# One store instead of two for each pair of experts' outputs

## The chip, the cores and the metric

The program runs on one core of one Trainium2 chip. The time is device microseconds of one execution of the whole program; before the change it is 3434.81 us (median of 3 runs, 3434.14 to 3435.31). The trace is of one execution: from its first to its last instruction it spans 3431.3 us, and that execution's own time is 3434.14 us.

## The reference

Two transformer blocks over 512 tokens of width 1024, all in float32. The first block ends in a hierarchical mixture of experts, which is the only part that the change touches: each token picks one of 8 groups and 2 of its 8 experts, and each of the 64 experts applies a gated two-layer network to the tokens routed to it.

```python
def hierarchical_moe(x2, w_group, b_group, w_expert, b_expert, w1, w3, w2):
    ...
    e_w, e_idx = lax.top_k(jax.nn.softmax(sel_logits, axis=-1), MOE_TOP_K)
    ...
    def expert_block(args):
        xb, e = args
        hid = jax.nn.silu(xb @ w1[e]) * (xb @ w3[e])
        return hid @ w2[e]

    y_slots = lax.map(expert_block, (x_slots, blk_eid)).reshape(n_blocks * MOE_BLOCK, D)
    y_assign = y_slots[dest].astype(jnp.float32) * s_gate[:, None]
    return jax.ops.segment_sum(y_assign, s_tok, num_segments=T).astype(x2.dtype)
```

w1 and w3 of an expert are 1024 x 512, w2 is 512 x 1024: 2 MiB each, 384 MiB for all 64 experts, and each is read once.

## The kernel before, in words

The expert stage gives each expert 32 rows ("slots"), so 64 x 32 rows of 1024 floats, which go to a tensor `y_slots` in device memory; further slots serve experts with more than 32 tokens, in a branch that this input does not take. After the stage GpSimd gathers each token's two rows from `y_slots` (L2502).

The stage works on 32 pairs of experts, 4 pairs to a pass of an outer loop of 8 passes. The engines run freely against each other, tied by semaphores:

- SyncE (`sp_moe`, `load_expert` L1060) streams the weights into 8 buffers of 2 MiB, 6 loads a pair (w1, w3, w1, w3, w2, w2). A load is 128 rows of 16 KiB. It waits until the matmuls that read its buffer have ended (`up_done` for w1 and w3, `down_done` for w2).
- TensorE (`pe_moe`, `pair`): 64 matmuls of w1 and w3 for both experts (L1145), every second pair 64 small ones that gather the tokens of the next four experts (L1130), then, with the hidden values back, four transposes (L1154) and 32 matmuls of w2 (L1164). These write one bank of 128 partitions: partitions 0 to 63 hold columns 0 to 511 of the two experts' 64 rows, partitions 64 to 127 columns 512 to 1023.
- VectorE (`dve_moe`): the product of the hidden values (L1397), then the copy of that bank to the buffer `yo[pr]` (L1402), where `pr` is 0 and 1 in turn. The copy waits on `y_sent0` or `y_sent1` until the store of two pairs before has landed. The next pair's L1397 stands behind it in VectorE's order.
- ScalarE (`act_moe`): Silu (L1233), copies (L1225, L1237), and last the store of the pair's output to `y_slots`. It waits for the copy, and the Silu of the next pair stands behind it.

ScalarE's stores and SyncE's loads are issued into queues of their own (q10 and q1 in the profile), and the 16 DMA engines of the core serve both.

Of the kernel before, what the change touches and what calls it, by code (L numbers as in the profile page):

```python
# [767 lines left out]
def spread(x, n):  # L768

    return x.rearrange("q (p k) -> q p k", k=n)  # L770


def by_place(x, n):

    return x.rearrange("q (k p) -> q p k", k=n)
# [210 lines left out]
CAP = 32  # L986
# [51 lines left out]
NGRP = NE // 4  # L1038
# [172 lines left out]
def act_moe(act, m, G, banks, y_slots):  # L1211
    turned = banks[2][:, :].rearrange("p (f c) -> p f c", f=FF // P)
    act.wait_ge(G["r_exp_in"], 1)
    act.activation(m.r8[1], m.r8[0], ACT.Exp).then_inc(G["r_exp"], 1)
    act.wait_ge(G["r_exp_in"], 2)
    act.activation(m.r1[3], m.r1[2], ACT.Exp).then_inc(G["r_exp"], 1)

    act.sem_inc(G["y_sent0"], 32)
    act.sem_inc(G["y_sent1"], 32)
    act.sem_inc(G["ov_sent"], 16)  # L1220

    def xt_copy(n):
        for d in range(2):
            act.wait_ge(G["gather_done"], n + d + 1)
            act.activation(m.xt[:, 4 * d:4 * d + 4, :],  # L1225
                           banks[5 + d][:, :].rearrange("p (a c) -> p a c", a=4), ACT.Copy)\
               .then_inc(G["xt_ready"], 1)

    def experts(i, last):
        for pp in range(4):  # L1230
            h, pr = pp // 2, pp % 2
            act.wait_ge(G["up_done"], 4 * i + pp + 1)
            act.activation(m.hs[64:128, :], banks[pr][0:64, :], ACT.Silu).then_inc(G["hs_ready"], 1)  # L1233
            if pr and not (last and h):
                xt_copy(4 * i + 2 * h + 2)
            act.wait_ge(G["ht_turned"], 4 * i + pp + 1)
            act.activation(m.ht, turned[:, :, 0:2 * CAP], ACT.Copy).then_inc(G["ht_ready"], 1)  # L1237
            act.wait_ge(G["yo_ready"], 4 * i + pp + 3)
            rows = y_slots[bass.ds(8 * CAP * i + 2 * CAP * pp, 2 * CAP), :]
            for half in range(2):  # L1240
                act.dma_start(rows[:, 512 * half:512 * half + 512], m.yo[pr][64 * half:64 * half + 64, :])\
                   .then_inc(G[f"y_sent{pr}"], 16)

    xt_copy(0)
    with act.Fori(0, NIT - 1) as i:
        experts(i, False)
    experts(NIT - 1, True)
    act.wait_ge(G["y_sent0"], 32 * NGRP + 32)
    act.wait_ge(G["y_sent1"], 32 * NGRP + 32)
    act.wait_ge(G["routed"], 1)  # L1250
    n = act.value_load(m.misc_i[0:1, 1:2], min_val=0, max_val=MORE - 1)
    with act.If(n > 0):
        with act.Fori(0, n) as j:
            act.wait_ge(G["ov_gathered"], j + 1)
            act.activation(m.xt[:, :, 0:CAP],
                           banks[5][:, 0:KT * CAP].rearrange("p (a c) -> p a c", a=KT), ACT.Copy)\
               .then_inc(G["ov_xt"], 1)
            act.wait_ge(G["ov_up"], j + 1)
            act.activation(m.hs[64:64 + CAP, :], banks[0][0:CAP, :], ACT.Silu).then_inc(G["ov_hs"], 1)
            act.wait_ge(G["ov_turned"], j + 1)  # L1260
            act.activation(m.ht[:, :, 0:CAP],
                           turned[:, :, 0:CAP], ACT.Copy)\
               .then_inc(G["ov_ht"], 1)
            act.wait_ge(G["ov_y"], j + 1)
            act.dma_start(y_slots[bass.ds(CAP * (j + MAIN), CAP), :].rearrange("s (h c) -> h s c", h=2),
                          m.yo[0][0:64, :]).then_inc(G["ov_sent"], 16)
            act.wait_ge(G["ov_sent"], 16 * j + 32)
# [8 lines left out]
def dve_moe(dve, m, G, banks):  # L1276
# [32 lines left out]
    pr = m.prod.rearrange("p t (g j) -> p t g j", g=NG)  # L1309
# [57 lines left out]
    def picks(width, n0):  # L1367

        io = m.iota[:, 0:width].unsqueeze(1).broadcast_to([P, T, width])
        for k, g in enumerate((m.G1, m.G)):  # L1370
            dve.tensor_tensor(g[:, :, 0:width], io,
                              m.yrel[:, k, :].unsqueeze(2).broadcast_to([P, T, width]),
                              ALU.is_equal).then_inc(G["g_step"], 1)
        dve.wait_ge(G["g_step"], n0 + 2)
# [9 lines left out]
    def experts(i, last):  # L1384
        for h in range(2):
            g = 2 * i + h
            dve.wait_ge(G["g_ready"], g + 1)
            dve.tensor_scalar(m.yrel, m.yrel, -float(P), None, ALU.add).then_inc(G["g_step"], 1)
            dve.wait_ge(G["g_step"], 3 * g + 3)
            if not (last and h):  # L1390
                dve.wait_ge(G["gather_done"], 2 * g + 2)
                picks(P, 3 * g + 3)
                dve.tensor_tensor(m.G, m.G, m.G1, ALU.add).then_inc(G["g_ready"], 1)
            for pr in range(2):
                n = 4 * i + 2 * h + pr
                dve.wait_ge(G["hs_ready"], n + 1)
                dve.tensor_tensor(by_place(m.hid[0:64, :], FF // P), spread(banks[pr][64:128, :], FF // P),  # L1397
                                  spread(m.hs[64:128, :], FF // P), ALU.mult)\
                   .then_inc(G["hid_ready"], 1)
                dve.wait_ge(G["down_done"], n + 1)  # L1400
                dve.wait_ge(G[f"y_sent{pr}"], 32 * g + 32)
                dve.tensor_copy(m.yo[pr], banks[3 + pr][:, :]).then_inc(G["yo_ready"], 1)  # L1402

    dve.wait_ge(G["zeroed"], 1)
    with dve.Fori(0, NIT - 1) as i:
        experts(i, False)
    experts(NIT - 1, True)
    dve.wait_ge(G["routed"], 1)
    n = dve.value_load(m.misc_i[0:1, 1:2], min_val=0, max_val=MORE - 1)
    with dve.If(n > 0):  # L1410
        dve.wait_ge(G["gather_done"], 2 * NGRP)
        dve.wait_ge(G["y_sent0"], 32 * NGRP + 32)
        dve.sem_inc(G["ov_step"], 1)
        with dve.Fori(0, n) as j:
            dve.wait_ge(G["ov_step"], j + 1)
            picks(CAP, 3 * NGRP + 2 * j)
            dve.tensor_tensor(m.G[:, :, 0:CAP], m.G[:, :, 0:CAP], m.G1[:, :, 0:CAP], ALU.add)\
               .then_inc(G["ov_g"], 1)
            dve.tensor_scalar(m.yrel, m.yrel, -float(CAP), None, ALU.add).then_inc(G["ov_step"], 1)
            dve.wait_ge(G["ov_hs"], j + 1)  # L1420
            dve.tensor_tensor(by_place(m.hid[0:CAP, :], FF // P),
                              spread(banks[0][64:64 + CAP, :], FF // P),
                              spread(m.hs[64:64 + CAP, :], FF // P), ALU.mult).then_inc(G["ov_hid"], 1)
            dve.wait_ge(G["ov_down"], j + 2)
            dve.wait_ge(G["ov_sent"], 16 * j + 16)
            dve.tensor_copy(m.yo[0][0:64, :], banks[3][0:64, :]).then_inc(G["ov_y"], 1)


def moe_block(nc, m, G, banks, A, eb_dram, y_slots, cleared):

    with nc.Block() as block:

        @block.sync
        def _(sp):
            sp_moe(sp, m, G, A, eb_dram)

        @block.tensor
        def _(pe):
            pe_moe(pe, m, G, banks)

        @block.scalar
        def _(act):
            act_moe(act, m, G, banks, y_slots)

        @block.gpsimd
        def _(pool):
            pool_moe(pool, m, G, cleared)

        @block.vector
        def _(dve):  # L1450
            dve_moe(dve, m, G, banks)
# [1242 lines left out]
```

## Time and profile before

| | |
|---|---|
| time, median of 3 runs | 3434.81 us |
| the profiled execution: its time, its span | 3434.14 us, 3431.3 us |
| expert stage, first to last L1145 | 962.5 to 1893.1 us |
| TensorE busy over the span | 2873.5 us (84%) |
| bytes moved | 590.79 MB, 172 GB/s over the span |
| in the expert stage | 428 GB/s |

In the page of the profile, part 2 cuts the span into 40 slices of 85.8 us; the digit in the line "DMA" is the busy share of the 16 DMA engines in tenths. Part 3 and its counterpart for a stretch list the queues: packets, bytes, and the time that those packets took as a share of 16 engines over that stretch. A packet there is one row that is moved, or one 4-byte write that tells a semaphore that an engine is through with its part.

### The profile page before, as it was taken

Reading aid. Unit: us, or ns where it says so; the run is one execution under the profiler, and the core shown is the slowest. Engines: PE = TensorE matmul, PEld = TensorE weight load, DVE = VectorE, ACT = ScalarE, POOL = GpSimd, SP = SyncE. Lnnn points to the kernel's source line nnn. Section 1 sums busy time; section 2 is a strip of 40 time slices with the busy share of each in tenths; the row PEclk is TensorE's granted clock in tenths of the full one; section 3 lists DMA queues with packets and bytes.
Section 4 is the critical chain, followed back from the end, with each engine's and each line's share of the span. In section 5 each row is a group of like instructions: output and inputs, shape, how many; then the busy total and the mean of one; then the engine's idle time right before and its main releaser. Section 6 shows DMA issues by size and latency. Waiting matters only on the chain. (4 is left out here: it accounts for less than half of the span.)

```text
span 3431.3 us, 28269 instructions
## 1 busy us (share of the span) xinstructions
PE 2873.5 (84%) x11588; PEld 1555.2 (45%) x11588; DVE 653.9 (19%) x1741; ACT 462.8 (13%) x1050; POOL 257.5 (8%) x247
## 2 busy tenths in 40 slices
PE   6999999998665556565554599999999999999998
PEld 5888766544632222232222364444444655444443
DVE  1222222101310001001000323321210214221102
ACT  1222232110100000000000213110000222100000
POOL 1101023200000000000000400110000200200000
PEclk9999999999887878778787798999999998999999
DMA  6222211122579999999999521022221211222220
GB/s 198 60 68 68 63 55 43 62 86 74 198 299 428 428 428 428 428 429 428 428 428 427 181 76 62 30 77 87 89 74 55 83 38 61 66 81 86 74 74 37
DMA packets 196307, 590.79 MB, mean 172 GB/s; under 512 B 17522, under 2 KB 145650, under 8 KB 171506
## 3 DMA queue, kind: packets, MB, share of 16 engines
q1 hardware_dynamic: 188898, 572.66, 43.1%
q10 hardware_dynamic: 5120, 8.39, 0.7%
q0 software_dynamic: 2192, 8.39, 0.6%
q8 instruction: 67, 1.10, 0.1%
q14 instruction: 30, 0.25, 0.0%
HBM read 572.57 MB, written 16.84 MB: 172 GB/s over the span
## 5 line engine op out<-in xcount | busy, mean ns | idle before, releaser
L2388 PE MATMUL bank<-arena 128*128 128x512 f32 (+2 forms) x1472 | 607.2, 575 | 9.1 <-DVE arena L1753 9.1
L1145 PE MATMUL bank<-arena 128*32 128x512 f32 x2048 | 291.8, 732 | 352.2 <-DMA arena<-in_moe_w 351.2
L355 PE MATMUL bank<-arena 128*128 128x384 f32 x1280 | 434.2, 492 | 14.6 <-DMA arena<-in_w_in 14.6
L2388 PEld LDWEIGHTS bank<-arena 128*128 128x128 f32 x1472 | 275.2, 191 | 339.2 <-issue 328.4
L355 PEld LDWEIGHTS bank<-arena 128*128 128x128 f32 x1280 | 299.1, 239 | 120.6 <-DMA arena<-in_w_in 14.8
L1145 PEld LDWEIGHTS bank<-arena 128*32 128x32 f32 x2048 | 80.8, 131 | 562.5 <-issue 562.5
L2397 PE MATMUL bank<-arena 128*128 128x512 f32 x704 | 303.2, 592 | 0.0
L1868 PE MATMUL bank<-arena 128*128 128x512 f32 (+3 forms) x736 | 251.4, 500 | 0.0
L2397 PEld LDWEIGHTS bank<-arena 128*128 128x128 f32 x704 | 133.1, 189 | 168.4 <-issue 168.4
L1868 PEld LDWEIGHTS bank<-arena 128*128 128x128 f32 x736 | 138.6, 190 | 102.0 <-issue 70.1
L1397 DVE TENSOR_TENSOR arena<-bank,arena 64x512 f32<-64x512 f32 x32 | 33.4, 1044 | 606.0 <-ACT arena L1233 606.0
L1130 PE MATMUL bank<-arena 128*128 128x128 f32 x1024 | 121.4, 280 | 16.3 <-DVE arena L1377 16.3
L1164 PE MATMUL bank<-arena 128*32 128x512 f32 x1024 | 119.5, 607 | 17.3 <-ACT arena L1237 17.3
L1130 PEld LDWEIGHTS bank<-arena 128*128 128x128 f32 x1024 | 118.3, 195 | 29.1 <-DVE arena L1377 16.5
L1233 ACT ACTIVATE arena<-bank 64x512 f32<-64x512 f32 x32 | 18.9, 592 | 718.6 <-PE bank L1145 718.6
L2439 DVE TENSOR_SCALAR arena<-arena 128x512 f32<-128x512 f32 x44 | 26.8, 609 | 456.3 <-ACT arena L2425 456.3
L2055 PE MATMUL bank<-arena 128*128 128x512 f32 x256 | 111.6, 592 | 1.4 <-ACT arena L2154 1.4
L351 PE MATMUL bank<-arena 128*128 128x512 f32 x256 | 110.9, 593 | 0.0
L2425 ACT ACTIVATE arena<-bank 128x512 f32<-128x512 f32 x44 | 26.3, 599 | 522.9 <-PE bank L2388 522.9
L1775 DVE SCALAR_TENSOR_TENSOR arena<-arena,bank 128x512 f32<-128x512 f32 x32 | 21.8, 687 | 356.4 <-PE bank L2397 270.0
L552 DVE TENSOR_TENSOR arena<-bank,arena 128x256 f32<-128x256 f32 x64 | 27.2, 426 | 324.7 <-PE bank L355 324.7
L1787 POOL TENSOR_TENSOR arena<-arena 128x1 f32<-128x1 f32 x20 | 13.0, 650 | 1006.3 <-DVE arena L1765 1006.3
(309 smaller groups left out, 2383.5 us busy)
## 6 DMA issues: line engine op xcount, KB each, us to landing
arena<-in_moe_w SPq DMA_DIRECT2D x192, 2048.0 KB, 24.5
arena<-in_w_up SPq DMA_DIRECT2D x44, 1024.0 KB, 7.8
arena<-in_w_in SPq DMA_DIRECT2D x52, 512.0 KB, 6.2
arena<-in_w_down SPq DMA_DIRECT2D x10, 2048.0 KB, 7.8
arena<-in_w_in SPq DMA_DIRECT2D x12, 1024.0 KB, 5.2
y_slots<-arena ACTq DMA_DIRECT2D x64, 128.0 KB, 8.2
arena<-in_w_in SPq DMA_DIRECT2D x4, 2048.0 KB, 10.1
arena<-in_w_out SPq DMA_DIRECT2D x4, 2048.0 KB, 8.5
```

The costliest lines, as they stand in the source:

```text
L351: ins = pe.matmul(banks[s % 2][:, :], w[:, k, tile(b)], m.aT[:, k, :], start=(k == 0), stop=(k == KT - 1))
L355: ins = pe.matmul(banks[s % 2][:, 0:CW], rows, w[:, k, :], start=(k == 0), stop=(k == KT - 1))
L552: dve.tensor_tensor(m.ra[n % 2], x, cos, ALU.mult)
L1130: ins = pe.matmul(banks[5 + d // 4][:, tile(d % 4)], m.hn[:, t, tile(d)], m.G[:, t, :], start=(t == 0), stop=(t == T - 1))
L1145: ins = pe.matmul(banks[pr][q:q + CAP, :], m.xt[:, k, c:c + CAP], up_view(m, slots[2 * e2 + up])[:, k, :], start=(k == 0), stop=(k == KT - 1))
L1164: ins = pe.matmul(banks[3 + pr][q:q + CAP, :], m.ht[:, f, CAP * e2:CAP * e2 + CAP], down_view(m, slots[4 + e2])[:, f, 512 * half:512 * hal ...
L1397: dve.tensor_tensor(by_place(m.hid[0:64, :], FF // P), spread(banks[pr][64:128, :], FF // P), spread(m.hs[64:128, :], FF // P), ALU.mult)\
L1868: ins = pe.matmul(out, a, b, start=(i == 0), stop=(i == len(terms) - 1))
L2055: ins = pe.matmul(row_banks(banks, 2 * l + 1, t)[half][:, :], m.mixT[:, k, tile(t)], slot_view(m, i)[:, k, :], start=(first and k == ks[0] ...
L2388: ins = pe.matmul(banks[2 * (j % 2) + half][:, part], w[:, k, c0:c0 + P], m.aT[:, k, part], start=(k == 0), stop=(k == KT - 1))
L2397: ins = pe.matmul(banks[2 * t + half][:, :], m.hidT[:, k, tile(t)], v[:, k % 4, 512 * half:512 * half + 512], start=(k == 0), stop=(k == N ...
L2439: own.do(dve.tensor_scalar(gc, gp[:, 0:S], m.wf[:, j, 0:1], m.wf[:, j, 3:4], ALU.mult, ALU.add))
```

## The change

The two stores of a pair, one for each half of the columns, become one. The old ones each took 64 partitions of `yo[pr]` to 64 rows of 512 columns. The new one takes all 128 partitions, and describes the same bytes of `y_slots` by three nested counts: 2 halves, 64 rows, 512 columns. The rows themselves stay pieces of 2 KiB. Each store still adds 16 to its semaphore, so every count of 32 becomes 16.

```diff
@@ act_moe
-    act.sem_inc(G["y_sent0"], 32)
-    act.sem_inc(G["y_sent1"], 32)
+    act.sem_inc(G["y_sent0"], 16)
+    act.sem_inc(G["y_sent1"], 16)
...
             act.wait_ge(G["yo_ready"], 4 * i + pp + 3)
-            rows = y_slots[bass.ds(8 * CAP * i + 2 * CAP * pp, 2 * CAP), :]
-            for half in range(2):
-                act.dma_start(rows[:, 512 * half:512 * half + 512], m.yo[pr][64 * half:64 * half + 64, :])\
-                   .then_inc(G[f"y_sent{pr}"], 16)
+            act.dma_start(y_slots[bass.ds(8 * CAP * i + 2 * CAP * pp, 2 * CAP), :]
+                          .rearrange("r (h c) -> h r c", h=2), m.yo[pr])\
+               .then_inc(G[f"y_sent{pr}"], 16)
...
-    act.wait_ge(G["y_sent0"], 32 * NGRP + 32)
-    act.wait_ge(G["y_sent1"], 32 * NGRP + 32)
+    act.wait_ge(G["y_sent0"], 16 * NGRP + 16)
+    act.wait_ge(G["y_sent1"], 16 * NGRP + 16)
@@ dve_moe
-                dve.wait_ge(G[f"y_sent{pr}"], 32 * g + 32)
+                dve.wait_ge(G[f"y_sent{pr}"], 16 * g + 16)
                 dve.tensor_copy(m.yo[pr], banks[3 + pr][:, :]).then_inc(G["yo_ready"], 1)
...
-        dve.wait_ge(G["y_sent0"], 32 * NGRP + 32)
+        dve.wait_ge(G["y_sent0"], 16 * NGRP + 16)
```

In ScalarE's order, the first two pairs of the loop's body read as follows before. `bank` is TensorE's output, `arena` the on-chip memory, and the shape behind a DMA is the nested counts of what it writes.

```order
L1233 ACTIVATE arena<-bank 64x512
L1237 ACTIVATE arena<-bank 128x256
L1238 REGISTER_ALU
L1241 ISA
L1241 DMA y_slots<-arena 64x512
L1241 ISA
L1241 DMA y_slots<-arena 64x512
L1232 REGISTER_ALU
```

And after the change, from the same place:

```order
L1233 ACTIVATE arena<-bank 64x512
L1237 ACTIVATE arena<-bank 128x256
L1238 REGISTER_ALU
L1239 ISA
L1239 DMA y_slots<-arena 2x64x512
L1232 REGISTER_ALU
```

One DMA and one address instruction are gone from each pair, and the DMA that stays has an outermost count of 2 where its two forerunners had 64. Nothing else moves on any engine.

## Rows read from the trace of the kernel before

**Rows 1.** The page, part 2: DMA share and GB/s in 40 slices.

```profile
DMA  6222211122579999999999521022221211222220
GB/s 198 60 68 68 63 55 43 62 86 74 198 299 428 428 428 428 428 429 428 428 428 427 181 76 62 30 77 87 89 74 55 83 38 61 66 81 86 74 74 37
```

**Rows 2.** Groups by line, 983.2:1884.36: busy us, mean ns, idle before, releaser.

```profile
L1145 PE MATMUL bank<-arena 128*32 128x512 f32 x1921 | 276.4, 737 | 351.2 <-DMA arena<-in_moe_w 351.2
L1164 PE MATMUL bank<-arena 128*32 128x512 f32 x960 | 112.2, 608 | 16.3 <-ACT arena L1237 16.3
...
L1397 DVE TENSOR_TENSOR arena<-bank,arena 64x512 f32<-64x512 f32 x30 | 31.4, 1045 | 575.5 <-ACT arena L1233 575.5
...
L1402 DVE COPY arena<-bank 128x512 f32<-128x512 f32 x30 | 20.8, 693 | 232.9 <-PE bank L1164 232.9
...
L1233 ACT ACTIVATE arena<-bank 64x512 f32<-64x512 f32 x30 | 17.7, 592 | 684.8 <-PE bank L1145 684.8
```

**Rows 3.** Timeline, TensorE: L1145 of the second and of the last pair.

```profile
983.20 9.38 PE L1145 MATMUL bank<-arena 128*32 128x512 f32 x64 [7.06 <-DMA arena<-in_moe_w]
...
1884.36 9.36 PE L1145 MATMUL bank<-arena 128*32 128x512 f32 x64 [14.46 <-DMA arena<-in_moe_w]
```

**Rows 4.** DMA queues and issues, 983.2:1884.36: packets, MB, share; KB, us to landing.

```profile
q1 hardware_dynamic: 25934, 377.73, 98.4%
q10 hardware_dynamic: 4901, 8.01, 2.3%
...
arena<-in_moe_w SPq DMA_DIRECT2D x178, 2048.0 KB, 24.5
y_slots<-arena ACTq DMA_DIRECT2D x60, 128.0 KB, 8.9
```

**Rows 5.** The page, part 3, queue q10 over the whole span.

```profile
q10 hardware_dynamic: 5120, 8.39, 0.7%
```

**Rows 6.** DMA queues and issues, 950:955.3: one store of 32 rows, 4 bytes each.

```profile
q1 hardware_dynamic: 48, 0.00, 0.4%
...
further_experts<-arena SPq DMA_DIRECT2D x1, 0.1 KB, 3.1
```

**Rows 7.** The same, 955.3:960: one load of one row, 128 bytes.

```profile
q1 hardware_dynamic: 2, 0.00, 0.0%
...
arena<-further_experts SPq DMA_DIRECT2D x1, 0.1 KB
```

**Rows 8.** The same, 1900:1904.5: the last pair's two stores, alone.

```profile
q10 hardware_dynamic: 160, 0.26, 26.8%
...
y_slots<-arena ACTq DMA_DIRECT2D x2, 128.0 KB, 2.3
```

**Rows 9.** Timeline, one pair in the middle, and the next pair's Silu.

```profile
1421.44 3.64 PE L1164 MATMUL bank<-arena 128*32 128x512 f32 x32 [0.53 <-ACT arena L1237]
...
1425.14 0.69 DVE L1402 COPY arena<-bank 128x512 f32<-128x512 f32 x1 [10.27 <-PE bank L1164]
...
1426.01 1.13 ACTq L1241 DMA_DIRECT2D y_slots<-arena  x2
...
1443.44 0.59 ACT L1233 ACTIVATE arena<-bank 64x512 f32<-64x512 f32 x1 [14.69 <-PE bank L1145]
```

**Rows 10.** Timeline, the end of the stage.

```profile
1870.69 1.12 ACTq L1241 DMA_DIRECT2D y_slots<-arena  x2
...
1901.06 1.12 ACTq L1241 DMA_DIRECT2D y_slots<-arena  x2
1905.20 0.34 SPq L2452 DMA_DIRECT2D arena<-in_norm_final_w  x1
...
1905.97 1.13 POOL L2502 DMA_INDIRECT arena<-y_slots,arena  x1 [993.43 <-POOLq L1431]
```

**Rows 11.** Instructions on `y_slots`, whole span: count, ns min/median/max, first and last start.

```profile
L1241 ACTq DMA_DIRECT2D y_slots<-arena x64: 473/482/615, 977.2 to 1901.6; - x64
```

**Rows 12.** The stream: us, busy of PE, PEld, DVE, ACT, POOL, clock, DMA share, GB/s.

```profile
983.20:1884.36 901.16, 514.03 (x3961) 226.05 (x3961) 82.60 (x117) 53.34 (x96) 0.00 (x0) 0.80 1.01 428
```

## The prediction

> **What bounds the kernel now.** I read the page's slices first: for ten slices, the expert stage, the 16 DMA engines stand at 9 tenths or more and move 428 GB/s [rows 1]. Then the groups by line in that stage: TensorE's w1/w3 matmuls (L1145) sit idle 351.2 us, all of it until weights arrive, while Silu and the product in turn wait only for TensorE, and the copy to `yo` only for the w2 matmuls [rows 2]. So the weight stream sets the pace. L1145 of the second pair starts at 983.20, of the last at 1884.36 [rows 3]; in between lie 1921 matmuls of 64 a pair [rows 2], 30 pairs, so a pair takes 901.16 / 30 = 30.04 us.
>
> What fills those 30.04 us on one DMA engine follows from the queues in the same stretch [rows 4]. The weights' queue took 98.4% of 16 x 901.16 = 14,419 us, which is 14,188 us, for 377.73 MB, which is 23,055 rows of 16 KiB: 615 ns a row. The stores' queue took 2.3%, 332 us, for 8.01 MB or 3911 rows of 2 KiB: 85 ns a row (2.3 is rounded, so 83 to 87); the 4-byte packets are counted in and small. A load of 128 rows gives each of 16 engines 8, so 6 loads are 48 x 0.615 = 29.5 us; the two stores add 8 rows, 0.68 us. Together 30.2 us against 30.04 measured: every engine is full, and all are equally full.
>
> **How many engines a transfer uses.** The engines' end reports can be counted. Over the program, the stores' queue has 5120 packets [rows 5]; 64 stores of 64 rows are 4096 of them, and the other 1024 are 16 for each store: 16 engines worked on it. The 32-row store elsewhere shows 48 packets, 32 rows and 16 reports [rows 6]. But the load of a single row shows 2 packets, one row and one report [rows 7]: it ran on one engine. The number of engines thus follows from how a transfer's outermost count can be dealt out. The new store has 128 on the on-chip side and 2 as the outermost count in `y_slots`. No transfer before the change has sides that differ so. If the outermost count of both sides must be dealt out evenly, 2 engines do the whole store, 64 rows each.
>
> The Trainium skill has this as a rule: in "DMA: Bandwidth & Descriptors", section "Why a DMA increments its semaphore by 16 and not by 1", a hardware-issued DMA takes the largest number of engines up to 16 that divides the slowest dimension of both sides, which for 128 and 2 is 2, and they are the lowest-numbered ones. The trace agrees on the number for 64, for 32 and for 1 [rows 5 to 7]; which engines they are it does not tell.
>
> **The sum, for two engines.** A pair then costs each of these two engines 64 rows x 85 ns = 5.44 us for the store instead of 0.68, which is 4.76 us more: 29.5 + 5.4 = 34.9 us instead of 30.2. The other 14 have 0.68 us less, which is worth nothing, since a load has landed only when all its 16 parts have.
>
> - Stream: 31 of the 32 stores are issued before the last pair's compute (the 31st at 1870.69, the last at 1901.06 [rows 10]), 31 x 4.76 = 148 us. Not all of it delays the last weights: rows of the last stores before it can still be queued behind them and go out while TensorE works on the last pair (1884.36 to 1901.06, 16.7 us, [rows 3, 10]). I take off 60 rows, about one store, 5 us: 143 us.
> - Tail: the last pair's two stores alone took 26.8% of 16 x 4.5 = 19.3 us for 128 rows, 151 ns a row, and landed in 2.3 us [rows 8]. The gather waits for them: it starts at 1905.97 [rows 10]. By 64 rows in place of 8 the tail grows by 56 x 85 ns = 4.8 us to 56 x 151 ns = 8.5 us, less the half microsecond of the issue that is gone (482 ns, [rows 11]): between 4 and 8, I take 4, since many rows in a row overlap better than eight.
> - Issues: 32 fewer of 482 ns on ScalarE are 15 us of an engine that waits 684.8 us for TensorE in this stage [rows 2, 11]. Worth 0 where the weights set the pace. The 960 reports fewer (1024 become 64), 4 bytes each, I count at nothing too.
>
> In all +147 us. The span goes from 3431.3 to 3578 us, and with the 2.8 us around it to 3581; the three runs' median lies 0.7 us over the profiled one, so I say 3582 us.
>
> **The added wait, and who stands behind it.** In the stream a store lands after 8.9 us, alone after 2.3 [rows 4, 8]. The 6.6 us between are about ten times 615 ns, for the 8 rows and 2 reports an engine has: each goes out behind one row of weights, the queues taking turns. A store of 64 rows then needs 64 x 0.70 = 45 us and some 2 to land. `yo[pr]` is wanted again after two pairs, 70 us, so the first stores are in time. But a pair brings only 48 weight rows, and 64 store rows want 64 turns, so the stores fall back by 16 turns less what they catch up, some 10 us a pair. After about three more pairs the copy (L1402) waits for `y_sent`; behind it stand the next product on VectorE and the next Silu on ScalarE, for which there are 18 us of slack (copy at 1425.14, next Silu at 1443.44, [rows 9]). Then TensorE, and with it the release of weight buffers, is held back, until the weights' queue on the two engines runs empty and store rows go one after another. In this the two engines are never idle, since store rows are queued all the while; that is why I charge the work, 34.9 us a pair, and nothing for the stall. The bound above: rows not covered by weight rows may cost 151 ns in place of 85. For 16 of 64 rows a pair that is 1.1 us, 31 times 33 us; for all 64, 31 x (9.66 - 0.68) = 278 us in all. Below: at the weights' own rate, 2 KiB is 77 ns, and 31 x 56 x 77 ns = 134 us with a tail of 4.
>
> **Rivals.**
>
> - Sixteen engines after all (the store is dealt out by its 128 on-chip rows or by merged counts). For it: the same bytes in the same 2 KiB rows as before, and the two old stores did use 16. Against: the one-row load shows that the hardware does not spread whatever comes. Then work per engine is 8 rows as before and only the issue goes: the tail gains 0.5 us, 3434 us, no change. The Trainium skill speaks for this outcome in the same page's "Rules for kernel authors", which recommends one 128-partition transfer over two of half the partitions; that advice supposes both spread over all 16, which no run shown here tells for this shape. Chance 9%.
> - Two engines, but a limit common to all 16 (the 428 GB/s belongs to memory, not to the engine), so that two engines speed up when the others pause. Bytes are the same, so the time would be 3435 to 3440. Against it: with nothing else in flight a row took 151 ns and not less than 85 [rows 8]. Chance 2%.
> - Two engines, but other ones each time. I take the same two throughout, without a row that shows it. If they changed, each engine's mean load would be as before, and the 4.8 us by which a single store sets two engines back would mostly vanish in the queue of weights ahead: 8 buffers, of which several are always on order (a load lands 24.5 us after its issue, [rows 4]). 3435 to 3460 us, chance 3%.
> - The store buffers bind and leave the two engines idle: stores one after another at a full turn for every row pace a pair at 45 us instead of 34.9, which would add another 30 x 10 = 300 us, 3880 us. That needs a weight row at hand for each store row, and there are 48 for 64, so at most part of it, 40 to 100 us: 3620 to 3680. It decides from the point where held-back weights arrive later than the stores end. Chance 7%.
> - The same two engines, as summed: 79%.
>
> **How the numbers follow.** 0.2% is 7 us, about what a measurement of this kernel tells from none. Faster by more needs a gain that no row offers: 1%. Within it: the first rival, 9%, and of the 5% of the next two all but 1%, less the 1% for faster, 12%. Slower: the rest, 87%. The likeliest case spans 3560 (rows at 77 ns, more of them hidden behind the last pair) to 3620 (33 us for uncovered rows). The range takes in the lower part of the stall: 3560 to 3640. The no-change cases stay outside, with the upper part of the stall.
>
> **What would show it.** After the change the stores' queue has 4096 rows and 32 x 2 reports, 4160 packets; 16 engines would give 4608. The share of the DMA engines in the stage falls from 1.01 [rows 12] to (14 x 29.5 + 2 x 34.9) / (16 x 34.9) = 0.87, the rate from 428 GB/s to 12.85 MB a pair (6 x 2.097 + 0.262) / 34.9 us = 368 GB/s. A store lands after 45 us or more instead of 8.9. L1145 of the second to the last pair take about 1044 us instead of 901; its idle time rises by some 140 us, still until weights or, where the stall holds it, behind the copy L1402. Nothing outside the stage changes. The forecast is wrong if the packets are 4608, and its size is wrong if the two engines are not full: a pace well over 34.9 us a pair.

## The result, and the profile after

The changed kernel takes 3567.93 us (median of 4 runs, 3565.05 to 3569.54) against 3434.82 us: 1.0387 of the time before, 95% interval 1.0372 to 1.0404. It is 133 us slower. The profiled execution spans 3565.1 us, 133.8 us more than before.

The page of the profile after, parts 1 to 3. DMA is the busy share of the 16 engines in tenths, over 40 slices of 89.1 us:

```profile
PE 2880.1 (81%) x11588; PEld 1558.2 (44%) x11588; DVE 651.8 (18%) x1741; ACT 462.7 (13%) x1050; POOL 257.4 (7%) x247
...
DMA  6222221121599998989798741122221111122210
GB/s 195 54 66 66 66 66 36 59 83 59 233 427 393 379 375 338 412 336 407 323 410 333 299 145 59 37 71 71 86 91 59 61 72 59 48 71 87 91 71 35
...
q1 hardware_dynamic: 188898, 572.66, 41.6%
q10 hardware_dynamic: 4160, 8.39, 0.6%
```

TensorE has the same work (before 2873.5 us busy), and the expert stage has a ragged rate where it had a flat 428 GB/s [rows 1]. The stores' queue q10 holds 4160 packets instead of 5120 [rows 5]: 4096 rows, as before, and 64 reports, two for each of 32 stores: two engines do each store.

The stream, from L1145 of the second pair to L1145 of the last, by the same two views as [rows 12] and [rows 4]:

```profile
984.77:2011.08 1026.31, 520.13 (x3960) 229.45 (x3961) 81.72 (x116) 53.43 (x96) 0.00 (x0) 0.75 0.90 378
```

```profile
q1 hardware_dynamic: 26110, 380.38, 88.2%
q10 hardware_dynamic: 3752, 7.57, 1.9%
```

1026.31 us for 30 pairs are 34.21 us a pair against 30.04, and the mean engine is busy 0.90 of it against 1.01. That mean hides that two of the 16 are full while 14 of them pause, as a stretch further down shows. The sum of the 133 us, from starts in the timelines (before: [rows 3, 10]):

| | before | after | more |
|---|---|---|---|
| L1145 of the second pair | 983.20 | 984.77 | 1.6 |
| from there to L1145 of the last pair | 901.16 | 1026.31 | 125.2 |
| from there to the first gather | 21.61 | 27.87 | 6.3 |
| first gather to the end of the span | 1525.3 | 1526.2 | 0.8 |

Where TensorE waits has changed too. Groups of the page, part 5 (line, engine, operation, count; busy us, mean ns; idle before, releaser):

```profile
L1145 PE MATMUL bank<-arena 128*32 128x512 f32 x2048 | 266.5, 679 | 236.6 <-DMA arena<-in_moe_w 235.6
...
L1154 PE MATMUL bank<-arena 128*128 128x128 f32 x128 | 27.5, 353 | 264.7 <-DVE arena L1396 264.7
...
L1401 DVE COPY arena<-bank 128x512 f32<-128x512 f32 x32 | 22.2, 693 | 802.7 <-DMA y_slots<-arena 772.0
```

L1145 idles less than the 352.2 us that its group has in the page of before, though the kernel is slower. The transposes L1154, which had idled 30.1 us there, idle 264.7 us for the product L1396 (L1397 before), and the copy to `yo` (L1401, before L1402) waits 772.0 us for stores. How that built up is seen in the copy's own rows, from the second to the thirteenth of 32, with the wait in brackets:

```profile
1006.49 0.69 DVE L1401 COPY arena<-bank 128x512 f32<-128x512 f32 x1 [10.26 <-PE bank L1164]
...
1072.15 0.69 DVE L1401 COPY arena<-bank 128x512 f32<-128x512 f32 x1 [10.26 <-PE bank L1164]
1104.05 0.69 DVE L1401 COPY arena<-bank 128x512 f32<-128x512 f32 x1 [8.43 <-DMA y_slots<-arena]
1144.57 0.69 DVE L1401 COPY arena<-bank 128x512 f32<-128x512 f32 x1 [15.13 <-DMA y_slots<-arena]
1185.01 0.69 DVE L1401 COPY arena<-bank 128x512 f32<-128x512 f32 x1 [21.79 <-DMA y_slots<-arena]
...
1347.62 0.69 DVE L1401 COPY arena<-bank 128x512 f32<-128x512 f32 x1 [37.35 <-DMA y_slots<-arena]
1387.66 0.69 DVE L1401 COPY arena<-bank 128x512 f32<-128x512 f32 x1 [36.94 <-DMA y_slots<-arena]
1402.28 0.69 DVE L1401 COPY arena<-bank 128x512 f32<-128x512 f32 x1 [9.95 <-DMA y_slots<-arena]
```

The fifth copy is the first to wait for a store. From then on copies stand some 40.4 us apart (1104.05, 1144.57, 1185.01), one store's time when every row takes turns with a weight row, while a pair of weights takes less: the nine pairs from 984.77 to 1285.97 take 33.47 us each. The copies fall 7 us a pair further behind the weights until the twelfth. By then TensorE is held back, and the next copy comes after 14.6 us (1387.66 to 1402.28). The rate of all engines in 40 slices of these 14 us, from 1388 to 1402, and the stores' queue:

```profile
GB/s 287 240 53 100 6 99 6 99 6 99 6 105 6 105 0 105 6 99 6 99 6 99 6 99 6 99 6 70 35 53 47 53 53 47 480 187 240 99 609 287
...
q10 hardware_dynamic: 137, 0.28, 5.1%
```

In between the rate falls to a mean of about 50 GB/s, what two engines move (the end of the stage, below, shows the same rate): first with weight rows among the store rows (99 and 6 in turn), then, from 53 and 47 on, with store rows alone. So the other 14 engines pause, and the two don't. A gap of 12 to 15 us between copies comes four times in the stage, and one of 8.4 us at its end.

The end of the stage, the timeline:

```profile
2011.08 8.55 PE L1145 MATMUL bank<-arena 128*32 128x512 f32 x64 [15.41 <-DMA arena<-in_moe_w]
2018.36 0.69 DVE L1401 COPY arena<-bank 128x512 f32<-128x512 f32 x1 [29.02 <-DMA y_slots<-arena]
2019.08 0.52 ACTq L1239 DMA_DIRECT2D y_slots<-arena  x1
...
2026.79 0.69 DVE L1401 COPY arena<-bank 128x512 f32<-128x512 f32 x1 [5.44 <-DMA y_slots<-arena]
2027.51 0.52 ACTq L1239 DMA_DIRECT2D y_slots<-arena  x1
...
2038.95 1.13 POOL L2501 DMA_INDIRECT arena<-y_slots,arena  x1 [1124.37 <-POOLq L1430]
```

And the rate of all DMA engines in 40 slices from 2026.5 to 2038, where only these stores move:

```profile
GB/s 50 57 43 57 50 50 57 43 57 43 57 57 43 57 43 57 57 43 57 43 57 50 50 57 43 57 50 50 57 43 57 43 36 28 21 0 0 0 0 0
...
q10 hardware_dynamic: 245, 0.49, 11.0%
```

The last two stores (2019.08 and 2027.51) are both issued after the last L1145 has started, so after all the weights that it waits for have landed; before it was only the last one [rows 3, 10]. From the last issue to the gather it is 11.4 us instead of 4.9.

### The profile page after: what moved, and what is told of

It is laid out like the page before. It is cut to its first block and busy times, and to the rows that moved or that the text cites. A ratio compares the mean times of both kernels' runs of the same rounds, so it can differ in the third digit from the quotient of the medians.

```text
span 3565.1 us, 28181 instructions
## 1 busy us (share of the span) xinstructions
PE 2880.1 (81%) x11588; PEld 1558.2 (44%) x11588; DVE 651.8 (18%) x1741; ACT 462.7 (13%) x1050; POOL 257.4 (7%) x247
## 3 DMA queue, kind: packets, MB, share of 16 engines
q10 hardware_dynamic: 4160, 8.39, 0.6%
## 5 line engine op out<-in xcount | busy, mean ns | idle before, releaser
L1145 PE MATMUL bank<-arena 128*32 128x512 f32 x2048 | 266.5, 679 | 236.6 <-DMA arena<-in_moe_w 235.6
L355 PE MATMUL bank<-arena 128*128 128x384 f32 x1280 | 434.3, 492 | 14.6 <-DMA arena<-in_w_in 14.6
L2387 PEld LDWEIGHTS bank<-arena 128*128 128x128 f32 x1472 | 275.8, 191 | 340.3 <-issue 330.4
L355 PEld LDWEIGHTS bank<-arena 128*128 128x128 f32 x1280 | 299.0, 239 | 120.8 <-DMA arena<-in_w_in 14.9
L1145 PEld LDWEIGHTS bank<-arena 128*32 128x32 f32 x2048 | 75.9, 123 | 424.9 <-issue 424.9
L1154 PE MATMUL bank<-arena 128*128 128x128 f32 x128 | 27.5, 353 | 264.7 <-DVE arena L1396 264.7
L2396 PEld LDWEIGHTS bank<-arena 128*128 128x128 f32 x704 | 133.0, 189 | 168.4 <-issue 168.4
L1867 PEld LDWEIGHTS bank<-arena 128*128 128x128 f32 x736 | 138.5, 190 | 101.5 <-issue 69.9
L1401 DVE COPY arena<-bank 128x512 f32<-128x512 f32 x32 | 22.2, 693 | 802.7 <-DMA y_slots<-arena 772.0
L1154 PEld LDWEIGHTS bank<-arena 128*128 128x128 f32 x128 | 18.2, 177 | 281.6 <-DVE arena L1396 281.6
L1130 PE MATMUL bank<-arena 128*128 128x128 f32 x1024 | 121.4, 280 | 16.3 <-DVE arena L1376 16.3
L1130 PEld LDWEIGHTS bank<-arena 128*128 128x128 f32 x1024 | 118.4, 195 | 29.1 <-DVE arena L1376 16.5
L2501 POOL DMA_INDIRECT arena<-y_slots,arena x8 | 7.7, 963 | 1126.5 <-POOLq L1430 1124.4
```

Source lines behind the costliest of these rows:

```text
L355: ins = pe.matmul(banks[s % 2][:, 0:CW], rows, w[:, k, :], start=(k == 0), stop=(k == KT - 1))
L1130: ins = pe.matmul(banks[5 + d // 4][:, tile(d % 4)], m.hn[:, t, tile(d)], m.G[:, t, :], start=(t == 0), stop=(t == T - 1))
L1145: ins = pe.matmul(banks[pr][q:q + CAP, :], m.xt[:, k, c:c + CAP], up_view(m, slots[2 * e2 + up])[:, k, :], start=(k == 0), stop=(k == KT - 1))
L1154: ins = pe.transpose(banks[2][:, tile(f)], m.hid[:, tile(f)], m.ident)
L1867: ins = pe.matmul(out, a, b, start=(i == 0), stop=(i == len(terms) - 1))
L2387: ins = pe.matmul(banks[2 * (j % 2) + half][:, part], w[:, k, c0:c0 + P], m.aT[:, k, part], start=(k == 0), stop=(k == KT - 1))
```

## The experiments

Two questions are open after the two traces. Is it the outermost count of 2 that costs, and not the merging, the size of the transfer or the third nested count? And is the stall of the copies a part of the price, or only a sign of it?

**One store, spread over all 16 engines.** Against the changed kernel:

```diff
-                          .rearrange("r (h c) -> h r c", h=2), m.yo[pr])\
+                          .rearrange("r (h c) -> (r h) c", h=2), m.yo[pr])\
```

> One store per pair, of all 128 partitions, but into a plain run of 128 half-rows of y_slots, so that the outermost count is 128 on both sides. (The halves of a row then lie apart, so the gather picks up other values than the reference's; bytes, rows and order of work are those of the changed kernel.) Theory, the outermost count of 2 confines the store to 2 engines: here 16 engines work on it, queue q10 has 4096 rows + 32 x 16 reports = 4608 packets, the stream is back at 428 GB/s and 30.0 us a pair, time 3434.5 (3431 to 3438). Rival, one transfer of 256 KB is itself the cost: 3560 to 3570. Rival, the full wait for one big store binds: over 3450.

Measured: 3433.81 us, 0.9993 of before (0.9983 to 1.0002): no change. (The ratios compare with runs of the kernel before that were taken beside each experiment, median 3435.8 us.) The stores' queue over the whole span, then the stream from the second to the last L1145 and the stores' queue in it:

```profile
q10 hardware_dynamic: 4608, 8.39, 0.6%
```

```profile
990.07:1891.16 901.09, 517.01 (x3960) 226.80 (x3961) 82.53 (x117) 53.33 (x96) 0.00 (x0) 0.80 1.01 428
...
q10 hardware_dynamic: 4450, 8.10, 2.3%
```

The queue has 512 reports for 32 stores, 16 each, and the stream takes 901.09 us against 901.16. Merging two stores into one transfer of 256 KB costs nothing here, and gains nothing that can be measured. The whole loss hangs on the form in which the destination is described. (The halves of a row lie apart in this kernel's `y_slots`, and in the next three the rows come in another order, so the values gathered are not the reference's; bytes and rows are the same.)

**Two stores, as before, with an outermost count of 2, 4 and 8.** Against the kernel before, with k the count:

```diff
-                act.dma_start(rows[:, 512 * half:512 * half + 512], m.yo[pr][64 * half:64 * half + 64, :])\
+                act.dma_start(rows[:, 512 * half:512 * half + 512].rearrange("(r a) c -> a r c", a=k),
+                              m.yo[pr][64 * half:64 * half + 64, :])\
```

The rows are interleaved because otherwise the outer step would follow on the inner one, and the three counts would describe the same plain run of 64 rows as before.

> The two stores of before, each of 64 partitions, but each with nested counts 2 x 32 x 512 in y_slots (the rows of a pair land in interleaved order, so other values are gathered). Theory: 2 engines for each store, 64 rows a pair on each as in the changed kernel, 4096 + 64 x 2 = 4224 packets in q10, the stage at 34.2 us a pair, time 3566 (3558 to 3575). Rival, merging is the cost: 3435.

> The same with nested counts 4 x 16 x 512. Theory, work on the fullest engine: 4 engines, 32 rows a pair on each against 8, 24 rows x 79 ns = 1.9 us a pair, times 30 and 2 us of tail, so +59: 3494 (3486 to 3500); 4096 + 64 x 4 = 4352 packets; no copy waits for a store, since 32 rows and 2 reports need fewer turns than a pair's 48 weight rows. Rival, the wait of the copy for its buffer is what costs: the wait is gone here, 3435 to 3440. Rival, three nested counts are slow as such: as two_2, 3566.

> The same with nested counts 8 x 8 x 512. Theory: 8 engines, 16 rows a pair on each against 8, 8 x 79 ns = 0.63 us a pair, times 30 and 0.6 of tail, +20: 3454 (3450 to 3458); 4096 + 64 x 8 = 4608 packets. Rival, the wait of the copy: 3435. Rival, nested counts as such: 3566.

Measured: 3568.88 us (1.0388 of before, 1.037 to 1.0405), 3496.02 us (1.0173, 1.0156 to 1.019) and 3459.01 us (1.0066, 1.0049 to 1.0083). The stores' queue in the three, each from its own page:

```profile
q10 hardware_dynamic: 4224, 8.39, 0.6%
```

```profile
q10 hardware_dynamic: 4352, 8.39, 0.6%
```

```profile
q10 hardware_dynamic: 4608, 8.39, 0.6%
```

These are 2, 4 and 8 reports for each of 64 stores: the outermost count is the number of engines. Their streams, in the view of [rows 12], each with the stores' queue in the same stretch:

```profile
985.31:2010.89 1025.58, 521.75 (x3961) 229.39 (x3961) 81.70 (x116) 53.32 (x96) 0.00 (x0) 0.76 0.90 378
...
q10 hardware_dynamic: 3823, 7.59, 1.9%
```

```profile
985.38:1944.39 959.01, 516.57 (x3960) 226.50 (x3961) 82.51 (x117) 53.26 (x96) 0.00 (x0) 0.78 0.97 405
...
q10 hardware_dynamic: 4153, 8.01, 2.2%
```

```profile
986.71:1907.16 920.45, 516.30 (x3960) 226.47 (x3961) 82.61 (x117) 53.33 (x96) 0.00 (x0) 0.79 1.00 421
...
q10 hardware_dynamic: 4437, 8.07, 2.3%
```

The stores' bytes in the stretch, in rows of 2 KB and divided by the engines of a store, are the rows that each of these engines moved (before: 8.01 MB on 16 engines [rows 4], 244 rows). The last column is how much longer than the 901.16 us of before the stream is, for each row more:

| engines a store | rows on each | more than before | stream, us | longer, us | a row more, ns |
|---|---|---|---|---|---|
| 16 (one store of 128) | 247 | 3 | 901.09 | -0.1 | |
| 8 | 493 | 248 | 920.45 | 19.3 | 78 |
| 4 | 978 | 733 | 959.01 | 57.9 | 79 |
| 2 (two stores) | 1853 | 1609 | 1025.58 | 124.4 | 77 |
| 2 (the change) | 1848 | 1604 | 1026.31 | 125.2 | 78 |

Two stores on two engines cost what one does, so merging is off the table. The price goes with the rows on the fullest engine, 77 to 79 ns each, and not with the number of nested counts, which is the same in the three. With 4 and with 8 engines no copy waits for a store at all; yet they lose 60 and 23 us. With 4 engines, the waits in the stream:

```profile
ACT arena L1233 <- PE bank L1145: 769.3, 31, 31.0
...
PE bank L1145 <- DMA arena<-in_moe_w: 406.4, 31, 18.0
DVE arena L1403 <- PE bank L1164: 239.3, 31, 10.3
```

The copy (here L1403) waits for TensorE alone, and nearly the whole loss is in TensorE's wait for weights, 406.4 us against the 351.2 of before. So the wait of the copy is not what costs there. The kernel with 8 engines came out at 3459, a microsecond above the bound I had set; its stream is 19.3 us longer as forecast (19), but it begins 3.5 us later in the profiled execution (986.71 against 983.20; in the kernel with one store of 128 it begins 6.9 us later), which no experiment explains.

**Four output buffers in the changed kernel.** The two buffers more lie in memory that only the routing uses:

```diff
-    m.yo = [sp(512) for _ in range(2)]
+    m.yo = [sp(512) for _ in range(2)] + [m.spare0, m.spare1]
...
-                          .rearrange("r (h c) -> h r c", h=2), m.yo[pr])\
-               .then_inc(G[f"y_sent{pr}"], 16)
+                          .rearrange("r (h c) -> h r c", h=2), m.yo[pp])\
+               .then_inc(G[f"y_sent{pp}"], 16)
...
-                dve.wait_ge(G[f"y_sent{pr}"], 16 * g + 16)
-                dve.tensor_copy(m.yo[pr], banks[3 + pr][:, :]).then_inc(G["yo_ready"], 1)
+                dve.wait_ge(G[f"y_sent{2 * h + pr}"], 16 * i + 16)
+                dve.tensor_copy(m.yo[2 * h + pr], banks[3 + pr][:, :]).then_inc(G["yo_ready"], 1)
```

> The changed kernel with four output buffers in place of two, so that a copy waits for the store of four pairs back. Theory, the two engines are full and the wait of the copy costs nothing by itself: the 772 us for which the copy waits for a store go down by more than half, the weights come at 48 rows at a full turn (33.5 us a pair instead of 34.2) for longer, but more store rows are left for the end, and the total stays: 3567 (3560 to 3575). Rival, the stall of the copies is part of the price: if it were all of what is not work on rows, 3500 or less.

Measured: 3565.97 us (3564.09 to 3568.34), 1.038 of before (1.0362 to 1.0397): the time of the changed kernel. Its waits in the stage, and four of its stores in the timeline:

```profile
DVE arena L1398 <- ACT arena L1235: 721.3, 31, 52.4
...
ACT arena L1235 <- issue: 336.3, 9, 58.6
PE bank L1147 <- DMA arena<-in_moe_w: 286.2, 25, 18.4
DVE arena L1403 <- PE bank L1166: 236.1, 31, 10.3
```

```profile
1235.82 0.54 ACTq L1241 DMA_DIRECT2D y_slots<-arena  x1
1274.93 29.91 ACTq L1241 DMA_DIRECT2D y_slots<-arena  x1
1314.99 29.69 ACTq L1241 DMA_DIRECT2D y_slots<-arena  x1
...
1544.39 53.95 ACTq L1241 DMA_DIRECT2D y_slots<-arena  x1
```

No copy waits for a store any more, but now the issue of a store itself takes up to 54 us on ScalarE where it took half a microsecond, as if the queue took no more rows until earlier ones were through; that reason is inferred. The stall has moved from VectorE to ScalarE and the time has not. That is what the theory of two full engines says, but it is a weaker test than I meant, since a stall of another kind took the first one's place. The forecast that the weights would keep the pace of 33.5 us for longer was not tested for the same reason.

**The same single store, issued by GpSimd.** ScalarE's issue is taken out, and GpSimd gets

```diff
+    def stores(i):
+        for pp in range(4):
+            pr = pp % 2
+            pool.wait_ge(G["yo_ready"], 4 * i + pp + 3)
+            pool.dma_start(y_slots[bass.ds(8 * CAP * i + 2 * CAP * pp, 2 * CAP), :]
+                           .rearrange("r (h c) -> h r c", h=2), m.yo[pr])\
+                .then_inc(G[f"y_sent{pr}"], 16)
```

> The one store of 2 x 64 x 512, issued by GpSimd instead of ScalarE. If it too runs on the same two engines each time: 3567 (3560 to 3580), with an extra microsecond for GpSimd's issue. If it runs on two engines that change from store to store, each engine's mean load is that of before, the work of 4.4 us on two engines is absorbed by the loads on order: 3436 to 3460, and the DMA share is back near 1. If it is spread over all 16: 3435. Its queue's packets (rows and reports) tell: 2176 of q0 before come from elsewhere.

Measured: 3455.77 us, 1.0058 of before (1.0041 to 1.0075). The engines' share in tenths, the rate and the queue from 1915 to 1928.4, where of the loads and stores only the last store is moved, and the stream:

```profile
DMA  0100000000023400400011111111111100000000
GB/s 0 49 0 0 0 0 0 0 0 0 0 4 28 28 0 24 24 0 0 24 37 73 49 49 49 49 49 61 61 49 49 49 37 0 0 0 0 0 0 0
DMA packets 529, 0.28 MB, mean 21 GB/s; under 512 B 464, under 2 KB 464, under 8 KB 528
...
q0 software_dynamic: 528, 0.27, 8.1%
```

```profile
988.07:1901.41 913.34, 518.54 (x3961) 227.16 (x3962) 82.54 (x117) 53.28 (x96) 23.90 (x30) 0.79 1.01 423
```

Of 528 packets of the store 464 are tiny and 64 are rows of 4 KB. The 464 are 16 reports and 448 others. The count alone leaves two readings: 2 engines move 32 rows each while the other 14 are given 32 fillers each (14 x 32), or all 16 move 4 rows and 28 fillers (16 x 28). The rate decides for the first: the store goes out at some 49 GB/s with a tenth of the 16 engines busy, as on two engines in the changed kernel. But the stream grows by 0.41 us a pair, not by 4.2, and all engines stay full (1.01). Two full engines that stay the same cannot give this; two that change from store to store can. That they change is inferred, since the trace does not number the engines. By contrast the changed kernel's loss of nearly the full 56 rows a pair speaks for ScalarE's stores going to the same two each time.

## Why the prediction was right, and where it was off

1. *The weight stream sets the pace, all 16 engines full.* Right. With 14 of them unburdened the stage still slows by the work of the fullest two, and its length follows that work in four kernels at 77 to 79 ns a row.
2. *The outermost count of 2 makes it two engines.* Right: 4160 packets, as forecast, and 2, 4, 8 and 16 reports a store where the outermost count is 2, 4, 8 and 128. The rule of the Trainium skill, "DMA: Bandwidth & Descriptors", section "Why a DMA increments its semaphore by 16 and not by 1", agrees with every kernel here. Its advice in "Rules for kernel authors", one 128-partition transfer over two of half the partitions, held only in the form with 128 as outermost count on both sides, and even there the gain was within 0.2%.
3. *The sum, +147 us.* Off: 133 us. The mis-sized term is the stream, 143 us forecast and 125 measured. It had two parts. The price of a row was taken as 85 ns from the queue's own packets; what a row adds to the stream is 78 ns (table above), close to the 77 ns of the lower bound, and over 1676 rows the difference is 12 us. And the number of rows ahead of the last L1145 was taken as 31 stores less about one, 1676 more than before on each engine; there were 1604, 72 fewer, 6 us. With the stall the last two stores are issued after it has started, and the two before them have not landed by then (the copies at 2018.36 and 2026.79 wait for them). I had described the stall and then left the issue times of the kernel before in the sum.
4. *The tail, +4 us between 4 and 8.* Measured 6.3, inside the bounds. In it two stores follow each other, and 64 rows on an engine go faster than eight did: from 2026.5 on they run at some 50 GB/s on two engines, which for 2 KB is 82 ns a row; the 151 ns of [rows 8] belong to short runs of rows.
5. *The stall of the copies costs nothing of its own.* Supported. A row costs 78 and 79 ns in the two kernels in which no copy waits for a store, and 78 and 77 ns in the two in which copies do. The pace of 34.2 us a pair stays under the 34.9 for which I charged the work. The forecast had the lag grow by 10 us a pair; it grew by 7, because the six reports of a pair's loads give store rows a turn as well (last section). Rows that go out uncovered were feared at 151 ns; nothing of that is seen, as at 53 and 47 GB/s on two engines (1388 to 1402) a row takes 82 ns.
6. *L1145 idles about 140 us more, or behind the copy.* The second: L1145 idles 115 us less, L1154 264.7 us in its place, both together 501 us over the span against the 352.2 and 30.1 us of before.
7. *The share of the engines 0.87, the rate 368 GB/s.* Measured 0.90 and 378. (The formula gives 0.865 for its 34.9 us, not 0.87.) The pace of 34.2 us explains 0.88 and 376. For the rest, the weights' queue moved 380.38 MB in the stretch, not 377.73, and its rows took 624 ns each (88.2% of 16 x 1026.31 us for 23,217 rows), not 615.

The rival of sixteen engines fell with 4160 packets. A limit common to all 16 fell with the kernels on 4 and 8 engines: their bytes are the same, and they lose. Engines that change each time is what GpSimd's queue appears to do and ScalarE's does not.

## What to carry to other kernels

Before two transfers are merged, look at the outermost count on both sides of the new one: it, and not the number of bytes or partitions, set how many DMA engines worked on it, and the packets of the queue (rows plus one report for each engine) show the number in the profile. In a stage that is bound by its DMA engines a transfer confined to a few of them costs the work of the fullest, here 78 ns for every 2 KB row beyond its even share, and the mean share of the engines hides it: 0.90 with two full. A wait that appears next to such a loss may be only where the time is spent; here the copies waited 772 us, and kernels with no such wait lost as much for each row.

## What the runs showed of the hardware that was not expected

- The issue of a store can block its engine: with four output buffers a store took up to 54 us to issue on ScalarE, with two buffers and single stores 0.5 us (one of 1.2 us at most). With two stores a pair on two engines one issue took 17 us.
- Rows of two queues took turns on an engine one by one, here 2 KB rows with rows of 16 KB, and a 4-byte report took a turn too. From 984.77 to 1285.97 the changed kernel's q10 has 971 packets, 485.5 on each of two engines, and nine pairs of weights have 9 x 54 = 486 on an engine (48 rows and 6 reports a pair). A turn is then 301.2 / 486 = 0.62 us, and 65 turns, a store of 64 rows and its report, are 40.3 us, as the copies show; at 82 ns a row the store takes some 5 us without the weights.
- An engine is not faster when the others pause: two of them move 50 GB/s in rows of 2 KB, 25 each, where sixteen move 428, 27 each, most of it in rows of 16 KB.
